# Larger packets for the state copies of a decoder step, nine copies issued later, and three steps in another order

**Profile.** The page is one execution under the profiler, slowest core; times in us unless marked ns, Lnnn a source line. Parts: engine busy times, 40 slices in busy tenths (PEclk is TensorE's granted clock), DMA queues, the critical chain, the costliest instruction groups (busy, mean ns, idle before and its releaser), DMA issues.

```text
span 782.4 us, 12528 instructions
## 1 busy us (share of the span) xinstructions
PE 708.0 (90%) x4785; PEld 382.7 (49%) x4785; DVE 409.8 (52%) x1052; ACT 220.4 (28%) x620; POOL 163.0 (21%) x202
## 2 busy tenths in 40 slices
PE   6989999989998999889999896999994989999896
PEld 4465444444544334344645544555552445564543
DVE  3223989999968884434442345445648334331213
ACT  6243132323215100023352522232410133332222
POOL 0614311022320235432010312321231002001000
PEclk9989999999999999999999999999997989999899
DMA  8667899489895867995973884968899949857901
GB/s 304 217 214 270 311 395 344 159 296 411 295 344 179 300 223 269 379 353 208 345 265 112 300 300 156 357 255 316 309 376 390 331 148 344 302 168 267 325 0 57
DMA packets 67828, 213.09 MB, mean 272 GB/s; under 512 B 5056, under 2 KB 28785, under 8 KB 61881
## 3 DMA queue, kind: packets, MB, share of 16 engines
q0 software_dynamic: 20320, 142.55, 49.3%
q1 hardware_dynamic: 47288, 69.64, 26.0%
q10 hardware_dynamic: 160, 0.11, 0.1%
HBM read 206.24 MB, written 64.68 MB: 346 GB/s over the span
## 4 chain that ended last, share of the span: by engine, by line
PE 61%; DVE 19%; DMA 9%; ACT 5%; issue 4%; POOL 1%; DVEq 0%; SPq 0%; ACTq 0%
PE psum L941 28%; PE psum L1007 10%; DMA ring<-in_w_in_odd 5%; PE psum L952 4%; PE psum L871 4%; DVE SA L2434 4%; PE psum L1096 3%; DVE ring L2431 2%; PE psum L1062 2%; PE psum L922 2%; PE psum L1329 2%; DMA ring<-in_cache_a_v,index_a 2%; DVE PD L2431 1%; PE psum L1250 1%; ACT Z L1473 1%
## 5 line engine op out<-in xcount | busy, mean ns | idle before, releaser
L941 PE MATMUL psum<-ring,XB 128*128 128x512 f32 (+3 forms) x760 | 328.6, 586 | 14.4 <-DMA ring<-in_w_in_odd 12.2
L941 PEld LDWEIGHTS psum<-ring,XB 128*128 128x128 f32 x760 | 144.5, 195 | 171.4 <-issue 154.2
L1007 PE MATMUL psum<-Z,ring 128*128 128x512 f32 x256 | 117.5, 605 | 1.5 <-issue 1.2
L1007 PEld LDWEIGHTS psum<-Z,ring 128*128 128x128 f32 x256 | 47.0, 192 | 61.8 <-issue 60.7
L1563 ACT ACTIVATE Z<-psum,stat 128x512 f32<-128x512 f32 (+3 forms) x38 | 24.1, 634 | 173.1 <-PE psum L941 172.0
L1902 DVE TENSOR_TENSOR RT<-Z,const 128x128 f32<-128x128 f32 (+6 forms) x43 | 11.5, 267 | 106.9 <-ACT Z L1563 96.0
L952 PEld LDWEIGHTS psum<-ring,XB 128*8 128x8 f32 x1664 | 40.9, 90 | 18.1 <-issue 16.9
L1727 ACT ACTIVATE SM<-SM,stat 128x128 f32<-128x128 f32 (+4 forms) x56 | 26.9, 480 | 79.0 <-DVE stat L2091 77.9
L952 PE MATMUL psum<-ring,XB 128*8 128x128 f32 (+3 forms) x1664 | 47.6, 267 | 1.5 <-ACTq L1544 1.5
L922 PE MATMUL psum<-ring,XB 128*128 128x512 f32 (+1 forms) x72 | 32.0, 594 | 2.3 <-DMA ring<-in_w_in_even 1.6
L1585 ACT COPY Z<-psum 8x128 f32<-8x128 f32 (+3 forms) x104 | 26.1, 251 | 25.6 <-PE psum L952 21.7
(11 more groups left out here) (382 smaller groups left out, 894.5 us busy)
## 6 DMA issues: line engine op xcount, KB each, us to landing
ring<-in_w_in_odd SPq DMA_DIRECT2D x9, 2048.0 KB, 15.9
ring<-in_w_in_even SPq DMA_DIRECT2D x6, 2048.0 KB, 13.5
ring<-in_cmp_w SPq DMA_DIRECT2D x4, 2048.0 KB, 13.1
ring<-in_w_in_odd SPq DMA_DIRECT2D x8, 1024.0 KB, 18.1
out_s_d_k<-in_state_d_k POOLq DMA_DIRECT2D x8, 1022.0 KB, 10.0
out_s_d_v<-in_state_d_v POOLq DMA_DIRECT2D x8, 1022.0 KB, 11.1
Z<-in_cmp_w POOLq DMA_DIRECT2D x5, 1024.0 KB, 7.8
ring<-in_state_d_v POOLq DMA_DIRECT2D x5, 1024.0 KB, 7.9
```

Source lines behind the costliest of these rows:

```text
L941: last = mm(out[:, 0:n], xT[:, k, t * 128:(t + 1) * 128], w[:, k * n:(k + 1) * n], start=k == 0, stop=k == KT - 1)
L1007: last = mm(out[:, h * 512:(h + 1) * 512], w[:, (r % 16) * CH + h * 128:(r % 16) * CH + h * 128 + 128], rowsT[:, at:at + 512], start=r == ...
```

**Old kernel.**

- time, median of 3 runs: 785.57 us (782.33 to 788.57)
- the profiled execution: time, span: 784.18 us, 782.4 us
- TensorE matmul busy: 708.0 us (90%)
- VectorE, ScalarE, GpSimd busy: 409.8, 220.4, 163.0 us
- moved by DMA: 213.09 MB, mean 272 GB/s
- TensorE waiting for second-layer input weights: 12.2 us
- mean granted TensorE clock: 0.97

**Reference program.**

```python
kd_all = [jnp.concatenate([d_bufs[2 * g], kd[g]], axis=1) for g in range(n_g)]
vd_all = [jnp.concatenate([d_bufs[2 * g + 1], vd[g]], axis=1) for g in range(n_g)]
...
oc = nsa_attention(qc, gl, kc_all, vc_all, fetch_k, fetch_v, kw_all, vw_all, kw0, pos, cmp_pos, cmp_w1, cmp_w2)
od = dilated_attention(qd, kd_all, vd_all, pos0s, pos)
mix = jnp.concatenate([oc.reshape(B, T, C_WIDTH) * jax.nn.silu(gc), od.reshape(B, T, D_WIDTH) * jax.nn.silu(gd)], axis=-1)
y = x + rmsnorm(mix @ w_out, post_w)
keep = lambda a, w: a[:, a.shape[1] - min(w, a.shape[1]):]
d_new = []
for g, (w, _) in enumerate(D_PAIRS):
    d_new += [keep(kd_all[g], w), keep(vd_all[g], w)]
return y, (kcr, vcr, ksel, vsel, keep(kw_all, C_WINDOW), keep(vw_all, C_WINDOW), *d_new)
```

**Patch.** The copies get other access patterns. Each was a run of equal contiguous pieces; now each is `apart` times `rows` pieces of `m` elements (4 bytes each), taken with the stride `apart * m`. The table of numbers of copies issued after a load is changed: after the loads of the recent keys and values and of the last dilated keys nine fewer are issued, after the first dilated values three more, and so six more after the last load. In the first layer's end `turn_mix` of the second prompt tile's first half moves behind `hid_out`; in gap 8 of the second layer the `extra` events stand ahead of the sample's step; the softmax of the recent window (`soft`, `w`) stands directly ahead of the rows of chunk 10.

```diff
-            13: [("turn_mix", 0, 0), ("spread", "a"), ("mixed", 0, 1)], 14: [("a_norm", 2), ("turn_mix", 0, 1)],
-            15: [("hid_out", 1, 0), ("hid_out", 1, 1), ("soft", "b")]}
+            13: [("turn_mix", 0, 0), ("spread", "a"), ("mixed", 0, 1)], 14: [("a_norm", 2)],
+            15: [("hid_out", 1, 0), ("hid_out", 1, 1), ("turn_mix", 0, 1), ("soft", "b")]}
...
         early, late = take.get(gap, (0, 0))
+        if gap == 8:
+            order += extra.pop(8)
         decode(order, dec, early)
         order += extra.get(gap, [])
...
     assert not dec and order[-2:] == [("probs", 29), ("output", 29)]
+    order.remove(("soft", "w"))
+    order.insert(order.index(("rows", 1, 10, 0)), ("soft", "w"))
...
-            pieces = next(k for k in range(1, new) if (new - 1) % k == 0 and (new - 1) // k * n <= PART)
-            m = (new - 1) // pieces * n
-            return [(bass.AP(dst.tensor, dst.offset + b * new * n, [[m, pieces], [1, m]]),
-                     bass.AP(src.tensor, src.offset + (b * old + old - new + 1) * n, [[m, pieces], [1, m]]))
+            apart, rows, m = PIECES[new - 1, n]
+            return [(bass.AP(dst.tensor, dst.offset + b * new * n, [[m, apart], [apart * m, rows], [1, m]]),
+                     bass.AP(src.tensor, src.offset + (b * old + old - new + 1) * n, [[m, apart], [apart * m, rows], [1, m]]))
                     for b in range(NB)]
 
+        PIECES = {(1024, 512): (2, 128, 2048), (511, 512): (2, 73, 1792), (127, 512): (1, 16, 4064), (511, 128): (1, 16, 4088)}
...
-        MOVED_AFTER = dict(ak=1, ck=1, cv=1, dk=1, wk=1, wv=2, ak0_0=0, ak0_1=0, rows1_2=4, av7_1=3, bv_1=3, bv_3=4,
-                           ck1_1=2, dk0_0=2, dk0_1=2, wk0_1=2, dk2_0=4, dk1_0=2, dk1_1=2, dv0_0=2, dv0_1=2)
+        MOVED_AFTER = dict(ak=1, ck=1, cv=1, dk=1, wk=1, wv=1, ak0_0=0, ak0_1=0, rows1_2=4, av7_1=3, bv_1=3, bv_3=4,
+                           ck1_1=2, dk0_0=2, dk0_1=2, wk0_1=0, wk0_0=0, dk2_0=2, dk1_0=1, dk1_1=1, dv0_0=4, dv0_1=3)
```

**After the run.** New time over old: 1.285, so slower.

The changed kernel takes 1011.39 us (1002.59 to 1016.36), the kernel before 785.69 us (782.33 to 790.88), each the median of ten runs: a ratio of 1.285 (95% interval 1.280 to 1.290). It is slower by 226 us. The number of instructions is the same, and so are the bytes but for 0.18 MB.

The account below looks back on a forecast made before the run. The prediction took the kernel as bound by DMA transfers where the change acts, full at about 365 GB/s from 560 to 632 us. It summed 785.6 - 14 + 2 = 773.6 and predicted 774 us, range 766 to 784.

Parts of the forecast that it names:

- The new pattern changes only the packets, and larger packets bring little: At the large copies: larger packets bring little, since the 1022 KB copies already land in about 11 us like 2 MB loads.
- Seven fewer copies by 592 us end the wait for second-layer input weights; 13 to 15 us: Between 560 and 632 us: about 5.2 MB, 14 us of transfer, goes from ahead of the weights, saving 13 to 15 us.
- Six more copies at the end cost 2 us: At the end, from 700 us: six more copies, about 4.6 MB or 13 us of transfer, cost 2 us.
- The three changes of order bring nothing: The three moves in instruction order: they move short work, and nothing was counted for them.
- The strongest way to the other side: At the end: ten copies delay both halves of the output weights by 13 us, the middle regains little; 788 us.

**Why the prediction was wrong.**

The prediction was 774 us (766 to 784), faster; measured were 1011 us.

**Main cause.** The new access patterns put each large copy on two DMA engines. The copies were flat runs, cut into 32 or 16 pieces of 64 KB over all sixteen engines. The change wrote them as 2 x 128 x 2048 and 2 x 73 x 1792 elements, with 2 as the outermost dimension. A 2 MB copy then takes 128 x 0.339 = 43 us on its two engines, where it took 5.8 to 9.4 us before. Loads that were not changed land late while such copies run: the first layer's keys from GpSimd's queue in 39.0 us instead of 6.8, 2 MB of compression weights from SyncE's queue in 35.5 instead of 13.1 (with 16 as the outermost dimension the two take 7.3 and 13.9 us). That such a load waits because a share of its rows goes through the two engines of a copy is read from these times; the trace does not name the engine of a packet. With 16 as the outermost dimension and nothing else altered the kernel took 781 us instead of 1011. With 2 kept as the outermost dimension and pieces of 64 KB it took 1006 us, so the piece size has no part in it.

**The new pattern changes only the packets, and larger packets bring little.** This is the step that failed. The prediction read the change of the pattern as a matter of packet size, judged it by landing times, and put it at nothing in its sum. It did not ask over how many engines a copy would be spread; that is worth 230 us. The packets did not become larger either. The old pattern was written with pieces of at most 2,048 elements, 8 KB, but the trace of before has packets of 65,536 and 65,408 bytes for these copies, so they became smaller. That had no effect: with 16 outermost, packets of 8 KB gave 781 us, and the old pieces of 64 KB 781 us.

**Seven fewer copies by 592 us end the wait for second-layer input weights; 13 to 15 us.** This was right in itself. With the copies cut as before and the new counts, TensorE is busy 39.8 of the 40 us from 592 to 632 us, against 25.6, its waits for these weights fall from 12.2 to 4.4 us, and the output weights are issued 14.9 us earlier. The list of sizes behind this term adds up to 7.1 MB and not to the 5.2 MB that it used; in the order of issue the seven are one copy of 2.1 MB, two of 1.05 and four of 0.26, which is 5.2 MB, so the term itself stands.

**Six more copies at the end cost 2 us.** This term was mis-sized. With the copies cut as before and the new counts TensorE waits 9.2 us for the output weights, and their first product begins only 6.8 us earlier than before although they were issued 14.9 us earlier. With the last six copies left out the wait is gone and the kernel takes 768.4 us instead of 780.6: 12 us, not 2 (10 us when each is held against the kernel before on its own chip). The six hold 5.0 MB, not 4.6. The prediction held the copies against the old schedule, in which the weights came 15 us later; the gain of the middle brings the weights forward into the very transfers that were moved there. It named 13 us of transfer but laid them where the DMA engines were busy to 0.72 from 700 to 750 us. That is an average: before, the share was 0.81 to 735 us and 0.50 behind it, and with the new counts it is 1.01 from 700 to 735 us.

**The three changes of order bring nothing.** They weren't tried alone. Counts and order together brought 5.8 us by the medians (a ratio of 0.994); the two terms above leave 14.9 less 10 to 12, or 3 to 5 us, so what the order brings is small and not shown.

**The strongest way to the other side** was named as the copies at the end, with 788 us. The copies at the end were a true cost, but not the one that decided; slower by over 1% had a chance of 0.07, and for another reason.

**What to carry to other kernels.**

Before a copy's access pattern is changed, ask for the size of its outermost dimension as well as for the length of its pieces: here 16 instead of 2 is worth 230 us in 1011, and 8 KB against 64 KB nothing. Copies confined to a few DMA engines did not show here as a full DMA share but as a low one (a third from 296 to 308 us), with other loads that land in about the time of the copy: look for long links of about equal length to different loads in the chain that ended last. And when transfers are moved from a full stage to a later one, place them against the schedule after the gain, since the work that comes earlier brings its own loads along.

**What the runs showed of the hardware.**

- A copy on fewer than sixteen engines brings small packets: 45,024, 18,432 and 5,376 more with 2, 4 and 2 engines and pieces of 8, 8 and 64 KB. Each number is that of one packet for each piece on each engine without data.
- A 1 MB copy lasted 3.2 to 7.5 us over sixteen engines, 10.0 to 13.1 us over four and 20.9 to 24.6 us over two, where no other of its kind was beside it.
- Between two and four engines a copy lies the difference between 1011 and 796 us; between four and sixteen only 15 us.
- GpSimd stood still once for 25.12 us before it issued a copy, with no cause that the profile shows. With pieces of 64 KB that wait was gone, another of 50.83 us stood elsewhere, and the kernel took about the same time (1006 us). What such waits cost is not shown.
- TensorE's granted clock was 0.87 over the span of the changed kernel against 0.97 before. From 263 to 308 us, where it worked 23.1 of 45 us, it was 0.80. Its matmuls were busy 733.6 us instead of 708.0 for the same work.
